# Twelve gate tiles taken out of the recurrence turns and computed as paired block products in the dense stage

## What was changed

Gates 0 to 11 become six further pairs of the same seven-product form, behind the five existing ones. Their results land in the PR rows 6 to 9 in turn, get their sigmoid in place on ScalarE, and go to DRAM from ScalarE's own DMA queue. The turns keep two gates each, the last one gate. The unit of filling becomes one matmul (`k`) instead of two, still in 36 shares. Several semaphores of the turns are merged (`turned` into `prod`, `masked` and `u_done` into `lev`, `nl`, `turn_c` and `x1c` into `chain_c`), with their counts adjusted and no wait added or taken away; the waits on counts of finished tiles move by SHIFT.

```diff
-G_TURNS = [4, 4, 4, 3, 3, 3, 3, 3]
+G_TURNS = [2, 2, 2, 2, 2, 2, 2, 1]
+G_PAIRS = 6
+G0 = 2 * G_PAIRS
+SHIFT = 6 * G_PAIRS
...
-NPAIR = 5
+W_PAIRS = 5
+NPAIR = W_PAIRS + G_PAIRS
...
+        def pair_rows(t):
+            if t < W_PAIRS:
+                return (S_R + 3 + 2 * t, S_R + 4 + 2 * t) if t < 2 else (2 * t - 4, 2 * t - 3)
+            return (6, 7) if (t - W_PAIRS) % 2 == 0 else (8, 9)
...
+                    tile = n if t < W_PAIRS else NSLOT + 2 * (t - W_PAIRS) + s
...
             for i in range(NITER):
-                g0 = G_PRE + sum(G_TURNS[:i])
-                fill = [(g0 + j, c, q) for j in range(G_TURNS[i]) for c in range(NCH) for q in range(4)]
+                g0 = G0 + G_PRE + sum(G_TURNS[:i])
+                fill = [(g0 + j, c, k) for j in range(G_TURNS[i]) for c in range(NCH) for k in range(KT)]
...
                     while fill and n_fill - len(fill) < asked[0] * n_fill // FILLS:
-                        g, c, q = fill.pop(0)
+                        g, c, k = fill.pop(0)
                         n = NSLOT + g
-                        half(n % 2, c, 2 * q, 2 * q + 2, 3 * n + c - 2, 16 * (n // 2 + 1))
+                        half(n % 2, c, k, k + 1, 3 * n + c - 2, 16 * (n // 2 + 1))
...
+            def paired_gates(t):
+
+                for s in range(2):
+                    act.wait_ge(sem("evac"), 6 * t + 12 + 3 * s)
+                    r_ = row(pair_rows(t)[s])
+                    A(r_, r_, ACT.Sigmoid).then_inc(sem("gate_act"), 1)
+                    act.wait_ge(sem("gate_act"), 2 * (t - W_PAIRS) + s + 1)
+                    act.dma_start(gate_scratch[:, 2 * (t - W_PAIRS) + s:2 * (t - W_PAIRS) + s + 1, :], r_.unsqueeze(1)
+                                  ).then_inc(sem(f"gate_row{pair_rows(t)[s]}"), 16)
+
+            for t in range(NPAIR):
+                first_product(t)
+                if t > W_PAIRS:
+                    paired_gates(t - 1)
+            paired_gates(NPAIR - 1)
...
-                n_fill, asked = 4 * len(fill), [0]
+                n_fill, asked = KT * len(fill), [0]
...
                     asked[0] += k
-                    while fill and n_fill // 4 - len(fill) < asked[0] * n_fill // FILLS // 4:
+                    while fill and n_fill // KT - len(fill) < asked[0] * n_fill // FILLS // KT:
                         gate_chunk(*fill.pop(0))
...
+                if t >= W_PAIRS + 2:
+                    for r_ in (na, nb):
+                        dve.wait_ge(sem(f"gate_row{r_}"), 16 * ((t - W_PAIRS) // 2))
...
-            pair_joins(4)
+            for t in range(4, NPAIR):
+                pair_joins(t)
...
             def turn(i):
...
                     gate_store(g0 + j)
+                    if j == 0:
+                        sample_first(i)
                     if j == 1:
-                        sample_first(i)
-                    if j == 2:
                         sample_second(i)
```

More of the change, by code:

```diff
@@ L426, in load_pair @@
                     n = 3 + 2 * t + s
+                    tile = n if t < W_PAIRS else NSLOT + 2 * (t - W_PAIRS) + s
                     sp.wait_ge(sem(f"w_in{n % 2}"), 16 * (n // 2))
-                    sp.dma_start(PAIRW[t % 2][s].rearrange("p k m -> p (k m)").unsqueeze(1), ins["w_all"][:, bass.ds(n, 1), :]
+                    sp.dma_start(PAIRW[t % 2][s].rearrange("p k m -> p (k m)").unsqueeze(1), ins["w_all"][:, bass.ds(tile, 1), :]
                                  ).then_inc(sem(f"w_in{n % 2}"), 16)
@@ L439, in _ @@
                 load_pair(t)
-            sp.wait_ge(sem("dense"), 33)
-            sp.wait_ge(sem("w_in1"), 16 * 6)
+            sp.wait_ge(sem("dense"), 33 + SHIFT)
+            sp.wait_ge(sem("w_in1"), 16 * (6 + G_PAIRS))
             load(13, 1)
-            sp.wait_ge(sem("w_in0"), 16 * 7)
+            sp.wait_ge(sem("w_in0"), 16 * (7 + G_PAIRS))
             load(14, 0)
-            sp.wait_ge(sem("dense"), 42)
+            sp.wait_ge(sem("dense"), 42 + SHIFT)
             load(15, 1)
[L447 to L451, removed]
+            for n in range(16, NSLOT):
+                sp.wait_ge(sem("dense"), 3 * n - 3 + SHIFT)
+                load(n, n % 2)
+            for n in range(NSLOT + G0, N_BR0 + 1):
+                sp.wait_ge(sem("dense"), 3 * n - 3)
+                load(n, n % 2)
             sp.wait_ge(sem("dense"), 3 * N_BR0)
@@ L545, in _ @@
             for c in range(3):
-                sp.wait_ge(sem(f"gate_out{c}"), 16 * (BR * KT + 1))
+                sp.wait_ge(sem(f"gate_out{c}"), 16 * (BR * KT - G0 + 1))
+            for r_ in range(6, 10):
+                sp.wait_ge(sem(f"gate_row{r_}"), 16 * G_PAIRS // 2)
         @block.tensor
@@ L572, in pairs @@
                     for c in range(NCH):
-                        half(1, c, 0, KT, 6 * j + 3 + c - 2, 16 * j + 16)
+                        half(1, c, 0, KT, 6 * j + 3 + SHIFT + c - 2, 16 * (j + G_PAIRS) + 16)
                     for c in range(NCH):
-                        half(0, c, 0, KT, 6 * j + 6 + c - 2, 16 * j + 32)
+                        half(0, c, 0, KT, 6 * j + 6 + SHIFT + c - 2, 16 * (j + G_PAIRS) + 32)
             pe.wait_ge(sem("w_in0"), 16)
@@ L643, in tile13 @@
             def tile13(c, lo, hi):
-                half(1, c, lo, hi, 6 * 6 + 3 + c - 2, 16 * 6 + 16)
+                half(1, c, lo, hi, 6 * 6 + 3 + SHIFT + c - 2, 16 * (6 + G_PAIRS) + 16)
             tile13(0, 0, KT)
@@ L670, in _ @@
             for c in range(NCH):
-                half(0, c, 0, KT, 6 * 6 + 6 + c - 2, 16 * 6 + 32)
+                half(0, c, 0, KT, 6 * 6 + 6 + SHIFT + c - 2, 16 * (6 + G_PAIRS) + 32)
             pairs(7, 10)
@@ L681, in _ @@
                             mm.then_inc(sem("dt_mm"), 1)
-            early = [(NSLOT + g, c) for g in range(G_PRE) for c in range(NCH)]
+            early = [(NSLOT + G0 + g, c) for g in range(G_PRE) for c in range(NCH)]
             def early_gates(k):
@@ L761, in _ @@
                 filler(3)
-                pe.wait_ge(sem("nl"), i + 1)
+                pe.wait_ge(sem("chain_c"), 9 * i + 1)
                 for q in range(4):
                     mm = blocks(ps[:, 3, q * RC:(q + 1) * RC], rkv_of(S_V, i, q), eye64)
-                mm.then_inc(sem("turned"), 1)
-                pe.wait_ge(sem("masked"), 2 * i + 1)
+                mm.then_inc(sem("prod"), 1)
+                pe.wait_ge(sem("lev"), 8 * i + 1)
                 for q in range(4):
                     mm = blocks(ps[:, 4, q * RC:(q + 1) * RC], b_of(i, q), eye64)
-                mm.then_inc(sem("turned"), 1)
-                pe.wait_ge(sem("masked"), 2 * i + 2)
+                mm.then_inc(sem("prod"), 1)
+                pe.wait_ge(sem("lev"), 8 * i + 2)
                 for q in range(4):
                     mm = blocks(ps[:, 5, q * RC:(q + 1) * RC], rkv_of(S_K, i, q), eye64)
-                mm.then_inc(sem("turned"), 1)
+                mm.then_inc(sem("prod"), 1)
                 filler(2)
                 for l in range(5):
-                    pe.wait_ge(sem("lev"), 5 * i + l + 1)
+                    pe.wait_ge(sem("lev"), 8 * i + l + 3)
                     for q in range(4):
@@ L780, in _ @@
                     filler(1)
-                    pe.wait_ge(sem("x1c"), 5 * i + l + 1)
+                    pe.wait_ge(sem("chain_c"), 9 * i + l + 5)
                     for q in range(4):
@@ L785, in _ @@
                     if l < 4:
-                        pe.wait_ge(sem("turn_c"), 3 * i + 1)
+                        pe.wait_ge(sem("chain_c"), 9 * i + 2)
                         for q in range(4):
@@ L790, in _ @@
                     filler(2)
-                pe.wait_ge(sem("u_done"), i + 1)
-                pe.wait_ge(sem("turn_c"), 3 * i + 3)
+                pe.wait_ge(sem("lev"), 8 * i + 8)
+                pe.wait_ge(sem("chain_c"), 9 * i + 4)
                 for c2 in range(2):
@@ L1150, in _, with first_product @@
             evac(S_R + 2, 6)
-            for t in range(NPAIR):
+            def first_product(t):
                 for q in range(2):
@@ L1169, in _ @@
                 A(as3(dst[:, n % 2, :]), ps3(3), ACT.Sigmoid, bias=v(b, n % 2)).then_inc(sem("lora_ev"), 1)
-            evac(6, 39, 0, 2)
+            for r_ in range(6, 10):
+                act.wait_ge(sem(f"gate_row{r_}"), 16 * G_PAIRS // 2)
+            evac(6, 39 + SHIFT, 0, 2)
             act.wait_ge(sem("k_ss"), 2)
@@ L1177, in _ @@
                 A(LL[:, t, :], LL[:, t, :], ACT.Exp, scale=-0.5).then_inc(sem("roots"), 1)
-            evac(6, 39, 2, 3)
-            evac(7, 42)
+            evac(6, 39 + SHIFT, 2, 3)
+            evac(7, 42 + SHIFT)
             for j in range(7, 10):
-                evac(2 * j - 6, 6 * j + 3)
-                evac(2 * j - 5, 6 * j + 6)
+                evac(2 * j - 6, 6 * j + 3 + SHIFT)
+                evac(2 * j - 5, 6 * j + 6 + SHIFT)
             act.wait_ge(sem("dt_mm"), 4)
@@ L1190, in gate_tile @@
                     act.wait_ge(sem("dense"), 3 * (NSLOT + g) + c + 1)
```

(51 more changed lines are left out.)

## What the kernel has to compute

```python
h = rmsnorm(x, norm_mix_g)
proj = h @ w_in
o_rwkv = rwkv7_mix(proj[..., :OFF_POOL])          # delta-rule state, step by step
o_pool = pool_mix(proj[..., OFF_POOL:OFF_CONV])
o_conv = conformer_conv(proj[..., OFF_CONV:OFF_SSM])
o_ssm = mamba2_mix(proj[..., OFF_SSM:OFF_GATE])   # chunked state-space scan
gates = jax.nn.sigmoid(proj[..., OFF_GATE:]).reshape(bsz, L, N_BRANCH, D_MODEL)
branches = jnp.stack([o_rwkv, o_pool, o_conv, o_ssm], axis=2)
up = jnp.einsum('blkc,kcd->blkd', branches, lw['w_branch'])
merged = jnp.sum(up * gates, axis=2)
x = x + merged @ lw['w_out']
x = x + hier_moe(rmsnorm(x, norm_ffn_g))
```

## Baseline

| | |
|---|---|
| median of 3 runs | 1586.95 us |
| profiled execution | 1588.03 us, span 1586.1 us |
| TensorE matmul busy | 1477.8 us, 93% of the span |
| VectorE, ScalarE, GpSimd busy | 669.5, 300.9, 184.3 us |
| mean granted TensorE clock | 0.974 |
| share of the chain of waits | TensorE 85%, DMA 5%, VectorE 3% |
| window 52 to 175 us (pairs) | TensorE busy 122.70 of 123 us, VectorE 63.80 us |
| window 690 to 760 us (turns) | TensorE busy 69.41 of 70 us, VectorE 28.60 us |

### Profiler output for the unedited kernel

One profiled execution on the slowest core, in us unless ns is written; L12 is line 12 of the kernel. 1 busy time (PEld: TensorE's weight loads), 2 busy tenths in 40 slices (PEclk: granted clock), 3 DMA queues, 4 the chain that ended last, 5 costly groups with the idle time before them and its releaser, 6 DMA issues.

```text
span 1586.1 us, 24873 instructions
## 1 busy us (share of the span) xinstructions
PE 1477.8 (93%) x10213; PEld 897.5 (57%) x10213; DVE 669.5 (42%) x1304; ACT 300.9 (19%) x521; POOL 184.3 (12%) x268
## 2 busy tenths in 40 slices
PE   8999999999999999999999999999999397879976
PEld 5888666566666666666666656666444232323322
DVE  5646179932333333434324224678644411101116
ACT  3001121321212121221212253000222111111113
POOL 3007400011111110100010000000000001101100
PEclk9999999999999999999999999999999599989997
DMA  7111011031422322121132121755002768676648
GB/s 218 30 50 54 5 41 40 27 119 59 115 68 60 120 51 81 51 74 44 50 113 72 38 102 58 293 200 215 38 27 76 289 254 338 242 257 220 217 182 320
DMA packets 47233, 194.59 MB, mean 123 GB/s; under 512 B 6408, under 2 KB 6904, under 8 KB 42512
## 3 DMA queue, kind: packets, MB, share of 16 engines
q1 hardware_dynamic: 28144, 116.13, 21.0%
q0 software_dynamic: 18976, 76.89, 13.5%
HBM read 352.94 MB, written 41.38 MB: 249 GB/s over the span
## 4 chain that ended last, share of the span: by engine, by line
PE 85%; DMA 5%; DVE 3%; issue 2%; SPq 2%; ACT 1%; another core or an unknown queue 0%; POOL 0%; POOLq 0%; DVEq 0%; ACTq 0%
PE ps L566 33%; PE ps L745 9%; PE ps L634 8%; PE ps L929 7%; PE ps L978 6%; PE ps L1078 6%; PE ps L1092 4%; PE ps L873 3%; DMA arena<-in_w_gu 3%; SPq L493 1%; PE ps L581 1%; DMA scr<-h_rows,idx 1%; PE ps L587 1%; PE ps L601 1%; PE ps L1057 1%
## 5 line engine op out<-in xcount | busy, mean ns | idle before, releaser
L566 PE MATMUL ps<-arena,wring 128*128 128x344 f32 x1728 | 543.3, 461 | 0.6 <-DVE arena L1487 0.6
L566 PEld LDWEIGHTS ps<-arena,wring 128*128 128x128 f32 x1728 | 313.3, 189 | 152.6 <-issue 1.9
L1078 PE MATMUL ps<-arena,scr 128*32 128x512 f32 x1280 | 148.0, 610 | 17.7 <-DMA arena<-in_w_gu 17.3
L745 PEld LDWEIGHTS ps<-scr 64*64 64x64 f32 x2560 | 91.4, 135 | 54.2 <-issue 53.1
L2129 POOL DMA_DIRECT2D gate_scratch<-stage x96 | 52.3, 546 | 593.4 <-ACT stage L1218 519.2
L745 PE MATMUL ps<-scr 64*64 64x64 f32 x2560 | 110.8, 223 | 0.6 <-ACT scr L1249 0.6
L929 PE MATMUL ps<-arena,wring 128*128 128x344 f32 x384 | 111.2, 451 | 0.0
L1078 PEld LDWEIGHTS ps<-arena,scr 128*32 128x32 f32 x1280 | 39.3, 112 | 111.9 <-issue 83.7
L929 PEld LDWEIGHTS ps<-arena,wring 128*128 128x128 f32 x384 | 72.5, 189 | 38.5
L1092 PE MATMUL ps<-arena,scr 128*32 128x512 f32 x640 | 75.5, 614 | 17.2 <-issue 15.8
L1218 ACT ACTIVATE stage<-ps 128x344 f32<-128x344 f32 x84 | 38.4, 457 | 273.7 <-PE ps L566 273.6
(11 more groups left out here) (424 smaller groups left out, 1620.0 us busy)
## 6 DMA issues: line engine op xcount, KB each, us to landing
arena<-in_w_gu SPq DMA_DIRECT2D x336, 512.0 KB
arena<-in_w_dn SPq DMA_DIRECT2D x80, 1024.0 KB
wring<-in_w_all SPq DMA_DIRECT2D x55, 512.0 KB, 3.6
gate_scratch<-stage POOLq DMA_DIRECT2D x96, 172.0 KB, 2.4
arena<-gate_scratch POOLq DMA_DIRECT2D x4, 2064.0 KB, 9.9
scr<-gate_scratch POOLq DMA_DIRECT2D x4, 2064.0 KB, 9.9
arena<-y_rows SPq DMA_DIRECT2D x16, 512.0 KB, 10.6
arena<-in_w_out SPq DMA_DIRECT2D x2, 2048.0 KB, 16.0
```

The lines of the kernel that those rows point to most:

```text
L566: mm = pe.matmul(ps[:, c, 0:CW], wring[:, slot, k, :], H[:, k, chunk(c)], start=k == 0, stop=k == KT - 1)
L745: mm_ = pe.matmul(dst[h, :], left[h, :], right[h, :], start=start, stop=stop)
L1078: mm = pe.matmul(ps[S * j:S * (j + 1), i % 2, :], XT[i % 2][:, k * P + S * j:k * P + S * (j + 1)], GU[j][:, k * 2 * HID:(k + 1) * 2 * HID] ...
```

## On the chip

New time over old: 1.0104, so slower.

The changed kernel takes 1602.26 us (median of four runs, 1598.03 to 1609.98) against 1586.86 us before; the ratio is 1.0104, with a 95% interval of 1.0061 to 1.0146. It is slower by about 15 us. The profiled execution took 1604.67 us, its span is 1602.8 us against 1586.1 us.

The account below looks back on a forecast made before the run. The prediction took TensorE, busy 93% of the span, as the bound. Turns 138 us shorter, dense stage 147 us longer and about 2 us more for ScalarE made +11 us: 1597 us, range 1584 to 1606.

Parts of the forecast that it names:

- The price of the two forms: Gate arithmetic on TensorE: twelve gates cost 166 us in the turns, 147 us as six dense-stage pairs.
- the 19 us of the forecast: TensorE arithmetic saved by computing twelve gates as pairs instead of in the turns, if nothing waits.
- A gate chunk in front of the sigmoid that the chain needs: First state-space products of a two-gate turn: a gate's sigmoid goes first on ScalarE and TensorE waits; 1.9 us put back.
- The second state-space products: Next state-space products in a two-gate turn: less filling while VectorE's last operand is awaited buys nothing; 1.7 us put back.
- The length of the turns: Turns: 56.4 us with two gates, 45 us for the last with one, 440 us in all, from 578.
- ScalarE between the last pair and the head sums: End of the dense stage: two sigmoids and a store delay the tanh the head sums wait for; about 2 us.
- The strongest way to the other side: Turns: if the two late chains shorten with fewer sigmoids in ScalarE's order, the full 19 us stay; 1568 us.

Follow-up runs that it names:

- all three experiments: Three edits of the changed kernel: filling moved within the turn (1573.82 us), one gate sigmoid put behind two others (1590.75 us), two gate pairs instead of six (1582.11 us).
- with two pairs: The changed kernel with two gate pairs instead of six, three gates in each turn and two in the last: 1582.11 us, ratio 0.9969 to the kernel before.

## Afterwards

### Why the prediction was right: the arithmetic was saved and the waits took it back

**The main cause.** The change made the kernel 15 us slower (1602.26 against 1586.86 us): the stages before the turns grew by 145.9 us, the turns shrank by only 134.7 us, and 5.5 us came behind them. Taking twelve gates out of the turns removed filling, the gate matmuls put between the steps of a turn, where TensorE waits for a chain through ScalarE and VectorE. At two places of each turn the waits rose to 13.7 and 10.9 us over the eight turns, from 3.6 us and next to nothing; with all waits of the turns taken together, TensorE idled 32.2 us there instead of 8.5. Computing those gates as pairs by seven products had saved only about 18 us. That this is the cause was shown by moving four of the 36 shares of filling from the state updates to behind them, in TensorE's and ScalarE's order, with all matmuls the same: the kernel then took 1573.82 us, 13 us less than before the change (ratio 0.9915, 0.9889 to 0.9942).

**The price of the two forms** (predicted: 166 us for twelve gates as filling, 147 us as six pairs). The pairs added 145.7 us, about 24.4 us each. The turns with the filling moved took 414.1 us against 578.1, so twelve gates as filling were worth 164 us there. The difference is a little over 18 us, close to the 19 us of the forecast.

**A gate chunk in front of the sigmoid that the chain needs** (predicted: 1.9 us a turn). A chunk is eight matmuls, and ScalarE takes it through one sigmoid. With two gates, 40 of the 48 filling matmuls have been asked for when 30 of the 36 shares have, and 40 is five full chunks; ScalarE's program therefore takes a chunk just there, as it did in the four-gate turns (also 40 units of 48). The measured wait is 1.76 us. With that chunk alone taken behind two sigmoids of the state-space part it was 0.24 us, and the kernel took 1590.75 us, 11.5 us less than the changed kernel's median. The prediction read this place's cost off the step from three to four gates, 14.7 us against 13.8 for the matmuls. That 0.9 us is a net figure, and the waits give 0.6 of it: a four-gate turn waits 1.19 us here, and a three-gate turn waits 0.59 us at the start of the next one, where a four-gate turn waits for nothing.

**The second state-space products** (predicted: 1.7 us a turn). The chain from the first products to the second is two copies, a table load and exponentials on ScalarE, and VectorE's products. In the three-gate turn before the change TensorE had eight gate matmuls to do meanwhile, and its next group began at 708.13 us where VectorE's last operand started at 707.46 us and took 0.42 us; the filling was just enough. With five matmuls it waited 1.46 us, and with eight again, when the filling was moved, not at all in the two-gate turns. The table load in that chain takes 1.28 us in the trace. The Trainium skill, "ScalarE: Activation LUTs", section "What ACT_TABLE_LOAD costs", gives about 1283 ns for every set, and the trace agrees.

**The length of the turns** (predicted: 56.4 us with two gates, 45 us for the last, 440 us in all). Measured: 56.3 to 57.5 us, 44.9 us for the last, and 443.4 us in all. Three of the seven two-gate turns took 56.3 to 56.4 us, as forecast. The others are longer for different reasons. Turn 0 lost 1.1 us before its state-space part; the granted clock at its start was 0.71, as it was before the change (0.72). Turn 1 had a single wait of 1.1 us for VectorE in the triangular inverse. Turn 4 lost 0.7 us before its state-space part, at the full clock, and 0.5 us behind its first new wait, where the clock fell; turn 6 lost 0.95 us in that way. So the clock that fell behind the new waits took about 1.5 us in these seven turns. The prediction priced every two-gate turn as an undisturbed one.

**ScalarE between the last pair and the head sums** (predicted: 2 us). This term was wrong. The head sums came 4.83 us behind the pairs, 0.10 us later than before. ScalarE's delay was there: its tanh began 1.45 us behind the end of the pairs, where before it began with that end. Only one gate sigmoid (1.06 us) stood in front of it, for the other had been done 7 us earlier, and no table load came between. But TensorE did not wait for it, since the matmuls of the plain tile behind the pairs last 4.89 us.

**What the sum left out.** The prediction gave +11 us; the medians give +15, the spans of the two profiled executions +17. Besides the 3 us in the turns, 5.5 us came behind them: 1.6 us before the second branch matmuls, 2.9 us because those ran at half clock in the profiled execution (6.68 us for twelve records; 3.74 us in the kernel before and in all three experiments), and 1.1 us later. The 1.6 us are the store of the last state, which VectorE waits for: it landed 4.3 us after its issue instead of 2.8. It took 4.2 to 4.3 us also with the filling moved and with the chunk behind the sigmoids, and 2.7 us with two pairs; why it lands later is open. Against that the dense stage was 3 us cheaper than forecast. The half clock in the second branch matmuls is not there in every execution: with the chunk behind the sigmoids the first twelve records took 5.53 us instead of 3.71 and the second had their full clock. The four runs of the changed kernel lie 12 us apart, with mean clocks of 0.967 to 0.973, the fastest with the highest.

**The strongest way to the other side** (1568 us, if the two late chains shortened too) did not come about by itself, but the run with the filling moved came within 6 us of it. Most of the gain was there to be had; the changed kernel had its filling in the wrong place.

### What to carry to other kernels

Work that fills another chain's gaps is worth less than its own duration when it is taken away: price each gap of the chain by the row that ends it, and count how much filling that gap keeps. When filling is thinned, spread what is left by the length of the gaps and not in even shares; here moving four of 36 shares was worth 28 us. And where a second engine follows the same count, look at what stands in its order directly before the operation that the chain waits for; that order alone was worth 11 us of the 28.

### What the runs showed of the hardware

TensorE's granted clock fell behind some of the new waits. In turn 4 of the changed kernel TensorE waited 1.76 us at 751 to 753 us, and the windows around it (length, busy time and records of TensorE's matmuls, its weight loads, VectorE, ScalarE and GpSimd, then the granted clock, the DMA share and GB/s) were

```profile
750.00:754.00 4.00, 2.24 (x14) 1.49 (x12) 0.96 (x1) 1.49 (x3) 0.54 (x1) 1.00 0.11 44
754.00:758.00 4.00, 4.00 (x17) 3.05 (x16) 1.77 (x8) 2.74 (x4) 0.00 (x0) 0.57 0.00 0
758.00:762.00 4.00, 3.69 (x28) 2.49 (x27) 2.47 (x7) 2.06 (x4) 0.00 (x0) 1.00 0.00 0
```

A mean of 0.57 says that most of the four microseconds ran at the lower of the two levels, 1.2 GHz instead of 2.4. The ten records of filling there took 4.25 us,

```profile
755.59 4.25 PE L579 MATMUL ps<-arena,wring 128*128 128x344 f32 x10
760.15 1.09 PE L862 MATMUL ps<-scr 128*64 128x128 f32 x16 [0.31 <-DVE scr L1795]
```

against 3.06 us for the same ten at full clock in turn 0. Most of that loss was hidden: the slower filling covered the second wait, which fell to 0.31 us from the 1.46 us of turn 0, and the turn lost 0.54 us between its first and its second state-space products. In turn 6, where the same happened, it lost 0.95 us. The same wait in turns 0, 1, 2, 3 and 5 was followed by no fall at all. In the one profiled execution with the first wait at 0.24 us, turns 1 to 6 show a clock of 1.00. The Trainium skill, "TensorE: Matmul & The Clock Gate", section "What's actually happening", has the clock gated by how busy TensorE has recently been, at one of two levels. The trace agrees with the two levels: in the half-clock branch matmuls behind the turns the weight loads start 0.57 us apart, where the 48 full-clock records of a tile take 14.04 us, 0.29 us each. That the same wait costs a fall in one turn and none in another is what this case adds. So an idle gap's price was its length in five of the seven two-gate turns, and 0.5 to 0.95 us more in the other two.
